# Moving a gate product to GpSimd, three pooled products to other attention steps, and recutting the final stretches

**Trace summary.** The page is one execution under the profiler, slowest core; times in us unless marked ns, Lnnn a source line. Parts: engine busy times, 40 slices in busy tenths (PEclk is TensorE's granted clock), DMA queues, the critical chain, the costliest instruction groups (busy, mean ns, idle before and its releaser), DMA issues.

```text
span 1269.9 us, 22414 instructions; the slowest of 8 cores (1267.2 to 1269.9 us)
## 1 busy us (share of the span) xinstructions
PE 1195.3 (94%) x7392; PEld 598.8 (47%) x7392; DVE 565.6 (45%) x1065; ACT 539.3 (42%) x761; POOL 192.4 (15%) x272
## 2 busy tenths in 40 slices
PE   2799989999999999999999999999999999999997
PEld 1354456654444444444445445665444444444445
DVE  0357968766311111212246796866631111112346
ACT  2485689957311111101147567995741111111114
POOL 2011532223010000000010153222300000000000
PEclk9999999999999999999999999999999999999998
DMA  9964254433173543133342424433315232323315
GB/s 179 199 148 84 51 84 87 81 55 58 24 121 64 100 67 67 34 52 55 60 62 55 86 53 77 92 73 63 53 26 89 35 66 41 60 46 50 60 30 199
DMA packets 34187, 94.75 MB, mean 75 GB/s; under 512 B 5536, under 2 KB 11296, under 8 KB 33312
## 3 DMA queue, kind: packets, MB, share of 16 engines
q0 software_dynamic: 24336, 75.41, 35.7%
q1 hardware_dynamic: 9744, 17.91, 4.3%
HBM read 158.22 MB, written 10.49 MB: 133 GB/s over the span
## 4 chain that ended last, share of the span: by engine, by line
PE 76%; ACT 8%; DVE 6%; DMA 5%; issue 4%; POOL 0%; DVEq 0%; ACTq 0%; POOLq 0%; SPq 0%
PE PS L844 29%; PE PS L872 10%; PE PS L803 6%; PE PS L827 6%; ACT ARENA L1058 5%; PE PS L669 5%; PE PS L555 4%; PE PS L882 4%; PE PS L653 2%; PE PS L916 2%; PE PS L571 2%; DMA RING<-w_ada 2%; DMA RING<-w_in 2%; DVE ARENA L1300 1%; PE PS L897 1%
## 5 line engine op out<-in xcount | busy, mean ns | idle before, releaser
L844 PE MATMUL PS<-HY,RING 128*128 128x512 bf16 x1728 | 374.6, 379 | 0.0
L844 PEld LDWEIGHTS PS<-HY,RING 128*128 128x128 bf16 x1728 | 168.8, 98 | 202.9 <-issue 0.8
L1505 DVE TENSOR_TENSOR ARENA<-PS,XB 128x512 bf16<-128x512 f32 x132 | 84.5, 686 | 327.9 <-PE PS L844 270.0
L1073 ACT ACTIVATE XB<-PS 128x512 bf16<-128x512 f32 x132 | 70.7, 596 | 353.1 <-PE PS L844 314.5
L1058 ACT ACTIVATE ARENA<-PS,NBA 128x1024 bf16<-128x1024 f32 x176 | 184.1, 1116 | 14.5 <-PE PS L654 12.9
L954 ACT ACTIVATE SQ<-X 128x512 bf16<-128x512 f32 (+1 forms) x118 | 70.3, 613 | 204.2 <-DVE X L1498 169.3
L1498 DVE SCALAR_TENSOR_TENSOR X<-PS,MOD,X 128x512 f32<-128x512 f32 x90 | 66.9, 748 | 154.7 <-PE PS L882 127.0
L555 PE MATMUL PS<-HY,RING 128*128 128x512 bf16 x528 | 121.8, 379 | 7.3 <-DVE TMPF L1295 4.6
L872 PE MATMUL PS<-ARENA,RING 128*128 128x512 bf16 x576 | 126.3, 379 | 0.7 <-issue 0.5
L669 PE MATMUL PS<-ARENA 128*128 128x129 bf16 x1408 | 108.7, 221 | 2.5 <-DVE TMPF L1436 1.2
L669 PEld LDWEIGHTS PS<-ARENA 128*128 128x128 bf16 x1408 | 80.9, 98 | 37.7 <-issue 35.7
(11 more groups left out here) (171 smaller groups left out, 1261.9 us busy)
## 6 DMA issues: line engine op xcount, KB each, us to landing
RING<-w_ffn_in POOLq DMA_DIRECT2D x44, 512.0 KB, 5.4
RING<-w_ada POOLq DMA_DIRECT2D x36, 512.0 KB, 7.3
RING<-w_in POOLq DMA_DIRECT2D x17, 512.0 KB, 6.6
RING<-w_ffn_out POOLq DMA_DIRECT2D x16, 512.0 KB, 5.4
X<-xin SPq DMA_DIRECT2D x6, 1024.0 KB, 10.2
RING<-w_out POOLq DMA_DIRECT2D x8, 512.0 KB, 7.9
yout<-X SPq DMA_DIRECT2D x8, 512.0 KB, 3.6
ARENA<-w_ada POOLq DMA_DIRECT2D x6, 512.0 KB, 25.5
```

The source lines that it names most:

```text
L844: ins = e.matmul(PS[:, base + t, :], slot[:, k, jj * 128:jj * 128 + 128], HY[:, k, tile(t)], start=(k == 0), stop=(k == 7))
L1073: e.activation(out=XB[:, b, :], in_=PS[:, psum.bank(key), :], func=AF.Silu).then_inc(*psum.empty(key))
L1505: e.tensor_tensor(out=ACTB[:, j, tile(t)], in0=PS[:, psum.bank(key), :], in1=XB[:, len(ffn_done) % 3, :], op=ALU.mult).then_inc(*psum.empt ...
```

**Old kernel.**

| | before |
|---|---|
| time, median of three runs (lowest) | 1272.26 us (1271.68) |
| the profiled execution, its own time | 1271.4 us |
| its span on the slowest core | 1269.9 us (cores: 1267.2 to 1269.9) |
| mean granted TensorE clock of the cores | 0.989 to 0.997 |
| TensorE matmul busy | 1195.3 us, 94% |
| VectorE busy | 565.6 us, 45% |
| ScalarE busy | 539.3 us, 42% |
| GpSimd busy | 192.4 us, 15% |
| chain that ended last, by engine | PE 76%, ACT 8%, DVE 6%, DMA 5%, issue 4% |

**Task.**

```python
h = rms_norm(x, norm1_g[l]) * (1.0 + sc1) + sh1
p_pool, p_q, p_k, p_v, p_uv = jnp.split(h @ w_in[l], SPLITS, axis=-1)
pooled = multiscale_pool(p_pool).reshape(B, L, N_POOL_GROUPS, POOL_GROUP)
y_a = jnp.einsum('blgc,gcd->blgd', pooled, w_pool[l]).reshape(B, L, POOL_WIDTH) * pool_scale[l]
...   # q, k with axial rope; k_all, v_all with the cache ahead
y_b = diff_attention(q1, q2, k1, k2, v_all, lam)          # p = softmax(s1) - lam * softmax(s2)
y_b = (rms_norm(y_b, subln_g[l]) * (1.0 - lam_init)).reshape(B, L, ATTN_WIDTH)
# y_c: u, v = gelu(uv); v = layer_norm(v); v = w_s @ v + b_s per chunk of 128; y_c = u * v
y_c = chunk_spatial_gating(p_uv, sgu_norm_g[l], w_sgu[l], b_sgu[l])
x = x + g1 * (jnp.concatenate([y_a, y_b, y_c], axis=-1) @ w_out[l])
h2 = rms_norm(x, norm2_g[l]) * (1.0 + sc2) + sh2
gate, up = jnp.split(h2 @ w_ffn_in[l], 2, axis=-1)
x = x + g2 * ((jax.nn.silu(gate) * up) @ w_ffn_out[l])
...   # after both layers
y = rms_norm(x, final_g)
```

**Change tried.** The second factor of the spatial gating, `biased * UT`, is issued by GpSimd in a new function `gated`, at three places around its rope additions; VectorE keeps the addition of the bias. VectorE's waits for `dve_sgu` go, one wait for the last product is put ahead of the output projection, and in the second layer's first tile the statistics products of the third tile's norm move behind one projection group. Three pooled products go from attention's steps 7, 8 and 18 to 10, 16 and 28. The last two stretches are 320 and 192 columns in place of 256 and 256, and within a stretch VectorE adds the squares of block 6 before the residual of block 7, not behind it. GpSimd's pair sums of the third tile are issued behind each of the four first loads of the feed-forward's weights, not before it.

```diff
--- before.py
+++ after.py
@@ -274,7 +274,7 @@
     dve_nb = count("dve_nb")
     dve_bn = count("dve_bn")
     dve_vn = count("dve_vn")
-    dve_sgu = count("dve_sgu")
+    pool_sgu = count("pool_sgu")
     dve_o = count("dve_o")
     dve_acc = count("dve_acc")
 
@@ -320,7 +320,7 @@
     ADA1_AT = {6: 0, 14: 2, 22: 4, 30: 6}
     ADA_MM = dict(zip((3, 13, 25, 37, 49, 61, 70, 80), range(8, 24, 2)))
     ADA_TURN = dict(zip((5, 17, 29, 41, 53, 63, 72, 82), range(8, 24, 2)))
-    POOLED_AT = dict(zip((0, 2, 4, 7, 8, 18), [(j, t) for j in range(2) for t in range(NT)]))
+    POOLED_AT = dict(zip((0, 2, 4, 10, 16, 28), [(j, t) for j in range(2) for t in range(NT)]))
     slot_of = {key: i % RING_SLOTS for i, (key, _, _) in enumerate(pieces)}
 
     piece_end = {}
@@ -332,7 +332,7 @@
     WO = [(m, t) for t in range(NT) for m in range(8)]
     FO_LAST = [(m, t) for t in range(NT) for m in (6, 7)]
 
-    STRETCH = ((0, 512), (512, 768), (768, 1024), (1024, 1280), (1280, 1536))
+    STRETCH = ((0, 512), (512, 768), (768, 1024), (1024, 1344), (1344, 1536))
     stretch_tile = lambda s: STRETCH[s][0] // 512
     NF = ("nf",)
     NF_BANK = (6, 7, 5, 4, 6)
@@ -383,7 +383,8 @@
 
     def rstd(tag, t):
         if tag == NF and t > 0:
-            return STG[:, (t - 1) // 2, 512 + (t - 1) % 2 * 256:768 + (t - 1) % 2 * 256]
+            lo, hi = STRETCH[t]
+            return STG[:, lo // 512 - 1, 512 + lo % 512:512 + lo % 512 + hi - lo]
         return (RSTD[:], STG[:, 0, 512:1024], STG[:, 1, 512:1024])[t]
 
 
@@ -706,11 +707,11 @@
 
             for t in range(NT):
                 sgv_mm(l, t, (lambda: stat_ffn(1, 18)) if l == 1 and t == 0 else None)
-                if l == 1 and t == 0:
-                    stat_ffn(2, 20)
-                    state["sq"] += 21
                 for half in range(2):
                     group(("p1", l, 0, half, t), ("in", l, 0), half * 128, t)
+                    if l == 1 and t == 0 and half == 0:
+                        stat_ffn(2, 20)
+                        state["sq"] += 21
                 if l == 0 and t == 1:
                     for m in range(4):
                         stat(("n1", 0), m, 2)
@@ -786,6 +787,7 @@
                     turn(l, TURN_AT[g])
 
             mixed = lambda k, t: POOLED[:, k, tile(t)] if k < 2 else HY[:, k, tile(t)] if k < 6 else UT[:, k - 6, tile(t)]
+            e.wait_ge(*pool_sgu.at((l, 1, NT - 1)))
             for g, (m, t) in enumerate(WO):
                 pk = ("out", l, m // 2)
                 key = ("wo", l, m, t)
@@ -1290,7 +1292,6 @@
             cs = slice((t - 1) * 512, t * 512)
             if n >= 2:
                 e.wait_ge(*pool_qk.at(ROTATED[n - 2]))
-            e.wait_ge(*dve_sgu.now())
             e.wait_ge(*act_ln.at(("xb",) + rk))
             e.tensor_tensor(out=TMPF[:, 2 * b, :], in0=PS[:, bk, :], in1=ROPEC[:, cs], op=ALU.mult).then_inc(*psum.empty(key))
             e.wait_ge(*psum.full(("rope",) + rk))
@@ -1394,15 +1395,12 @@
             for j in range(2):
                 key = ("gate", l, t, j)
                 e.wait_ge(*psum.full(key))
-                if dve_sgu.n:
-                    e.wait_ge(*dve_sgu.now())
+                if t > 0:
+                    e.wait_ge(*pool_sgu.at((l, j, t - 1)))
                 biased = (RSTD[:], STG[:, 0, 512:1024])[j]
                 e.tensor_tensor(out=biased.rearrange("p (c n) -> p c n", c=4),
                                 in0=PS[:, psum.bank(key), :].rearrange("p (c n) -> p c n", c=4),
                                 in1=BSG[:, l * 2 + j, :].unsqueeze(1).to_broadcast([128, 4, 128]), op=ALU.add).then_inc(*psum.empty(key))
-                e.wait_ge(*psum.emptied(key))
-                e.wait_ge(*psum.emptied(("u", l, j, t)))
-                e.tensor_tensor(out=UT[:, j, tile(t)], in0=biased, in1=UT[:, j, tile(t)], op=ALU.mult).then_inc(*dve_sgu.up((l, j, t)))
 
         def ev_v(l, c):
             key = ("v", l, c)
@@ -1686,8 +1684,8 @@
             if s > 0:
                 resid_last(6, s)
                 scaled(s - 1, (0,))
+            add_squares(NF, 6, s, 15 + 2 * s)
             resid_last(7, s)
-            add_squares(NF, 6, s, 15 + 2 * s)
             if s > 0:
                 scaled(s - 1, (1,))
         scaled(4)
@@ -1709,8 +1707,19 @@
         def first_ada_piece(j):
             e.dma_start(out=ada_home(j), in_=w_ada[0, j]).then_inc(*ada_first[j - 4].up(j))
 
+        def gated(l, t):
+            for j in range(2):
+                biased = (RSTD[:], STG[:, 0, 512:1024])[j]
+                e.wait_ge(*psum.emptied(("gate", l, t, j)))
+                e.wait_ge(*psum.emptied(("u", l, j, t)))
+                e.tensor_tensor(out=UT[:, j, tile(t)], in0=biased, in1=UT[:, j, tile(t)], op=ALU.mult).then_inc(*pool_sgu.up((l, j, t)))
+
         def rotated(l, i):
+            if i == 3:
+                gated(l, 0)
             for half in range(2):
+                if half == 1 and i in (3, 1):
+                    gated(l, 1 if i == 3 else 2)
                 for t in (1, 2):
                     rk = (l, i, half, t)
                     b = rope_no[rk] % 2
@@ -1755,7 +1764,6 @@
                     for t in range(2):
                         for m in (1, 3, 5, 7):
                             pair_sum(key[1], m, t)
-                pair_sum(key[1], 2 * n + 1, 2)
             if key in (("in", 0, 3), ("in", 1, 7)):
                 l = key[1]
                 if l == 0:
@@ -1798,6 +1806,8 @@
                 e.wait_ge(*psum.full(piece_end[in_slot[i]]))
             e.dma_start(out=RING[:, i, 0:nk * PIECE], in_=src).then_inc(*ring_in[i].up(key))
             in_slot[i] = key
+            if key[0] in ("gate", "up") and key[2] < 2:
+                pair_sum(key[1], 4 * key[2] + 2 * (key[0] == "up") + 1, 2)
```

**After the run.** The edit hardly moved the run time (-0.39%).

The changed kernel takes 1268.01 us (median of nine runs, 1266.32 to 1269.09). Its ratio to the kernel before, run beside it, is 0.9961, with a 95% interval of 0.9953 to 0.9970: about 5.0 us less. (Before, run beside it, took 1273.00 us, the median of seven executions; two more, at 1380 and 1468 us, were disturbed and are in no ratio.)

What follows compares the result with a forecast made beforehand. TensorE, busy for 94% of the span, was taken to set the time, so only its idle time and the tail could be won: 3.5 + 0.8 + 1.0 + 0.2 + 0 = 5.5 us off 1272.3, about 1266.8 us, range 1263.2 to 1271.4.

Steps and rivals of the forecast that it cites:

- The gate product off VectorE: q and k projections, both layers: gate product leaves VectorE's chain for GpSimd; 3.5 us back of 5.8 us of waits.
- The second layer's statistics product, moved behind a projection group,: Second layer: the product no longer waits 1.1 us for ScalarE, but VectorE's norm comes a little later; 0.8 us won.
- Loads issued ahead of GpSimd's pair sums: Feed-forward: one late piece costs 1.0 us; loads issued ahead of the pair sums take that away, 1.0 us won.
- The pooled products, moved to other steps,: Attention: they only move between steps and keep their matmul and VectorE pass; 0.2 us won.
- The end: Final stretches: some 0.8 us saved behind the last matmul, about 0.8 lost at the last residual; 0 in sum.
- the collision that was foretold: Final stretches: the previous stretch's scaling, grown to about 1.5 us, stands ahead of the last residual; costs about 0.8 us.
- The way to a slower kernel: GpSimd's six more products per layer stretch VectorE's passes, rope waits return, last scaling delays the end over 1 us: 1274 us.

**Why the prediction was nearly right, and which of its steps failed.**

The prediction said 1266.8 us, 5.5 us off, with 1263.2 to 1271.4 as the range; 1268.01 us and 5.0 us were measured. The sum came closer than its terms, and that is luck: the main term was 1.3 us too small, the loads gave 0.3 us more than expected and the last projection 0.4 us that the prediction did not have, while the statistics product gave 0.8 us less, and attention became 1.5 us longer in place of 0.2 us shorter.

- **The gate product off VectorE** was the main term, 3.5 us of 5.8 us of waits in the q and k projections. It is the main cause of the outcome, and it was sized too small: these stages became 4.8 us shorter (56.1 to 54.0 and 53.6 to 50.9 us), and with this part alone the kernel took 1266.47 us, a ratio to before of 0.9958 against 0.9961 for the whole change. TensorE's waits for rope products went from 4.6 to 0.3 us, those for the maxima from 1.2 to nothing. The prediction had left much of the later waits standing, because the sliding sums stay on VectorE; but VectorE came to the first rope product 2.6 us earlier (1.20 us behind the first bias, 3.77 before), and the later waits went as well.
- **The second layer's statistics product, moved behind a projection group,** was to win 0.8 us of 1.1. This step failed: it won nothing, 56.3 us for the stage before and after. The wait moved to the next thing that needs ScalarE. The prediction read whom the product waited for, and not what ScalarE had to do next: its root (the two passes on STG below) still stands in its queue ahead of the evictions that free TensorE's banks, and TensorE waits 1.2 us for these on the slowest core. The rows after:

```profile
668.94 0.67 ACT L961 ACTIVATE STG<-PS,EPSB 128x512 f32<-128x512 f32 x1
669.70 0.63 ACT L964 ACTIVATE STG<-STG 128x512 f32<-128x512 f32 x1
670.23 1.07 ACT L983 ACTIVATE ARENA<-PS 128x512 f32<-128x512 f32 x2
...
670.96 1.89 PE L572 MATMUL PS<-RING,HY 128*128 128x512 bf16 x8 [1.16 <-ACT ARENA L983]
```

- **Loads issued ahead of GpSimd's pair sums** were to win 1.0 us. The first feed-forward groups became 0.9 us shorter in the first layer and 0.4 in the second (41.9 us in the changed kernel and in the one with only the pooled products put back; 42.7 and 42.5 with the gate product moved alone). In the first layer the fourth load is now issued 0.7 us after the first feed-forward matmul, where it was 3.8 us. The second layer was missed because the profiled core had no such wait there, while others had: before, the cores took 42.1 to 42.7 us for the stage, and after 41.9 (two at 42.1).
- **The pooled products, moved to other steps,** were to give 0.2 us, as nothing but a move. This failed in sign: moved alone they made attention 1.0 and 0.6 us longer in the two layers. With them put back in the changed kernel, attention in the first layer was 0.8 us shorter; in the second it stayed at 103.2 us, as the old steps lose 1.2 us there in another place, with the gate product off VectorE. The prediction counted a pooled product's own work, which is the same at every step, and not the bank it fills: at steps 16 and 28 the next user of PSUM bank 7 comes one step later, and VectorE, busy with a head, has not emptied it.
- **The end** was to give 0: 0.8 us saved behind TensorE's last work by the narrower last stretch, and 0.8 lost ahead of it, as the wider scaling stands before the last residual. The saving is exact: from the end of the last statistics product to the end of the kernel it went from 8.0 to 7.2 us. TensorE's part before that grew by 1.0, from 32.0 to 33.0, so the end costs 0.2. No run had this part alone; the reading is from the trace. The rows of the last stretch after:

```profile
1254.38 2.47 PE L918 MATMUL PS<-ARENA,RING 128*128 128x192 bf16 x28
...
1255.96 1.49 DVE L1284 TENSOR_TENSOR X<-X,STG 128x1280 f32<-128x1280 f32 x1 [0.40 <-ACT STG L1088]
...
1257.37 0.35 DVE L1484 TENSOR_TENSOR XB<-POOLED,SQ 128x192 bf16<-128x192 f32 x1
1257.64 0.41 DVE L1491 SCALAR_TENSOR_TENSOR X<-PS,MOD,X 128x192 f32<-128x192 f32 x1
1257.87 0.24 PE L526 MATMUL PS<-XB,ONES 128*128 128x192 bf16 x1 [1.02 <-DVE XB L1484]
```

  The last matmul of the projection ends near 1256.85 (TensorE then idles 1.02 us until 1257.87), and the residual that reads it starts at 1257.64: the scaling of the 320-column stretch, 1.49 us, and the addition of squares now ahead of the residual hold it for about 0.7 us. Before, the residual waited for TensorE instead. This is the collision that was foretold. Not foretold was another 0.57 us in the third stretch, where TensorE waits for squares that were ready before. The cut of these stretches did not change, so the new order of VectorE's work is what is left to cause it. The row after:

```profile
1243.28 0.27 PE L528 MATMUL PS<-SQ,ONES 128*128 128x256 bf16 x1 [0.57 <-ACT SQ L956]
```

- **The way to a slower kernel** was that GpSimd's products stretch VectorE's passes. It did not come: with the gate product left out altogether, so that neither engine multiplies, the two projection stages took 54.0 and 51.0 us; in the changed kernel, with it on GpSimd, they took 54.0 and 50.9.

One term was not in the prediction at all, and cost the first layer 1.6 of the 3.7 us it could have won. After the change the cores show that layer's q and k stage in two sizes, 52.4 us on three and 54.0 on five. On the five, the granted clock is 0.55 to 0.62 over the 3.8 us behind TensorE's wait of 1.99 us, so mostly at the lower of its two levels (1.2 and 2.4 GHz); on the three it is 1.00. Core 0 and core 3 after (windows: busy us by engine, then granted clock, DMA share and GB/s):

```profile
118.00:122.00 4.00, 4.00 (x23) 1.72 (x25) 2.24 (x5) 0.55 (x2) 3.40 (x3) 0.57 0.01 2
```

```profile
118.00:122.00 4.00, 4.00 (x40) 2.21 (x39) 3.16 (x6) 1.90 (x4) 4.00 (x5) 1.00 0.18 68
```

The eight matmuls behind the wait, which ends at 117.95 us on core 0 and at 117.14 on core 3, take 3.40 us on core 0 and 1.89 on core 3. Before, three of the eight cores (0.55 to 0.63) had the same fall, and it cost nothing: all eight took 56.1 us, because the slow matmuls ended within the time that TensorE would have waited for VectorE anyway (the three wait 2.9 to 3.3 us for rope products over both layers, the other five 4.5 or 4.6). With VectorE quicker, that cover is gone. Why some cores have the fall and others not, behind the same wait, no run here tells.

The rule for two engines on one memory bears on the term that did not come. The Trainium skill, "SBUF — State Buffer", section "SBUF: two separate sides", says that VectorE and GpSimd share one pair of ports, held for a whole instruction, and that of VectorE's instructions those with two SBUF inputs, or in a two-port mode, compete for it. The trace agrees: VectorE's bias and rope passes, which read PSUM, take 0.68 us beside GpSimd's product of 1.15 us, while a GpSimd addition beside the sliding sums, which read SBUF twice, takes 2.70 us and not 1.25:

```profile
129.50 4.59 DVE L1301 TENSOR_TENSOR ARENA<-ARENA 128x1583 f32<-128x1583 f32 x2
129.73 2.70 POOL L1730 TENSOR_TENSOR ARENA<-TMPF 128x512 bf16<-128x512 f32 x1 [0.77 <-DVE TMPF L1298]
```

The gate product itself has two SBUF inputs; in VectorE's program it was one of those that collide (1.24 us beside GpSimd's addition, 0.69 alone), and taking it away took a collision away. "Perfetto Trace Analysis" of the Trainium skill, section "Optimizing Scalar/DVE Operations", warns that offloading from VectorE to GpSimd may not help for that reason. Here it helped, by 5.6 us in the two q and k stages with the gate product moved alone.

**What to carry to other kernels.**

Where TensorE waits for a chain on another engine, take out of that chain what nobody waits for, even if the engine that gets it is slower: here 1.15 us on an idle GpSimd cost nothing that showed, 0.69 us on VectorE did. When side work is moved between steps, look at the buffer it fills and who needs that buffer next, and not only at its duration. A wait that is removed may have covered a loss behind it, and a wait that is stepped over comes back at the next thing queued on the same engine.

**What the runs showed of the hardware.**

- TensorE's granted clock was 0.55 to 0.63 over 3.8 us behind one and the same wait of 2.0 us, on some cores of an execution and not on others: three of eight before, five with the pooled products moved alone, five after, four with the gate product alone, two with the pooled products put back, five with the gate product left out. These are counts of one execution each and do not follow the change. The fall came with GpSimd's gate products beside it and without. Its cost is 1.6 us where nothing covers it.
- VectorE started one instruction about 0.35 us late, with no releaser in the trace, in the same place on all eight cores of two kernels whose VectorE program is the same up to there, and in another place once that program was changed. Its cause is open.
- The last projection of the second layer took 86.5 us in every kernel where VectorE does not do the gate product, and 86.8 to 86.9 where it does, though no gate product runs anywhere near it. A wait of 0.2 us for VectorE's residual in this stage, before, is gone after; the cause of the rest is open.
